# Two-layer decoder trunk on 8 cores: position bias as a factor after the exponential, held-back weight loads, and a new order in the convolution and attention stages

**Profile.** The page is one execution under the profiler, slowest core; times in us unless marked ns, Lnnn a source line. Parts: engine busy times, 40 slices in busy tenths (PEclk is TensorE's granted clock), DMA queues, the critical chain, the costliest instruction groups (busy, mean ns, idle before and its releaser), DMA issues.

```text
span 1586.8 us, 23168 instructions; the slowest of 8 cores (1580.4 to 1586.8 us)
## 1 busy us (share of the span) xinstructions
PE 1496.3 (94%) x8322; PEld 767.3 (48%) x8322; DVE 645.8 (41%) x1148; ACT 407.7 (26%) x723; POOL 148.5 (9%) x278
## 2 busy tenths in 40 slices
PE   1879999999999999999998999998999999999996
PEld 0334554545555555555555344444555555555553
DVE  1775765842243224322376134444224322422257
ACT  2421111331100110011242666663110011011133
POOL 1000001010000000000001122211000000000000
PEclk9999999999999999999999999998999999999998
DMA  9542216442232223222114777674222221322224
GB/s 198 145 79 62 41 25 62 36 67 32 30 41 38 32 30 40 40 30 38 28 21 65 118 109 108 109 111 74 40 36 38 41 36 27 49 32 38 41 60 173
DMA packets 64144, 96.02 MB, mean 61 GB/s; under 512 B 17154, under 2 KB 34050, under 8 KB 64002
## 3 DMA queue, kind: packets, MB, share of 16 engines
q0 software_dynamic: 47888, 70.99, 31.3%
q1 hardware_dynamic: 16146, 23.54, 5.0%
HBM read 153.22 MB, written 14.30 MB: 106 GB/s over the span
## 4 chain that ended last, share of the span: by engine, by line
PE 90%; DVE 4%; DMA 2%; issue 2%; ACT 1%; SPq 1%; DVEq 0%; ACTq 0%; POOLq 0%
PE ps L432 41%; PE ps L412 23%; PE ps L397 11%; PE ps L506 7%; PE ps L535 2%; DVE H L810 1%; DMA X<-xT 1%; PE ps L582 1%; PE ps L540 1%; PE ps L374 1%; PE ps L587 1%; DMA WR<-wp 1%; PE ps L488 1%; SPq L1086 1%; DVE YST L810 1%
## 5 line engine op out<-in xcount | busy, mean ns | idle before, releaser
L432 PE MATMUL ps<-H,WR 128*128 128x448 bf16 (+1 forms) x3520 | 655.9, 348 | 7.8 <-DVE H L810 7.3
L432 PEld LDWEIGHTS ps<-H,WR 128*128 128x128 bf16 x3520 | 341.4, 97 | 321.3 <-issue 16.1
L412 PE MATMUL ps<-SB,WR 128*128 128x448 bf16 (+1 forms) x2080 | 387.5, 347 | 1.3 <-DMA WR<-wp 1.3
L855 DVE TENSOR_TENSOR SB<-SG,ps 128x448 bf16<-128x448 f32 (+1 forms) x220 | 133.7, 608 | 510.3 <-PE ps L432 508.4
L691 ACT ACTIVATE SG<-ps 128x448 f32<-128x448 f32 (+1 forms) x220 | 117.4, 534 | 722.2 <-PE ps L432 722.1
L412 PEld LDWEIGHTS ps<-SB,WR 128*128 128x128 bf16 x2080 | 200.7, 97 | 185.3 <-issue 2.2
L1075 POOL DMA_DIRECT2D WR<-wp x266 | 140.7, 531 | 1344.9 <-PE ps L432 601.1
L841 DVE TENSOR_TENSOR X<-X,ps 128x448 f32<-128x448 f32 (+1 forms) x280 | 167.1, 608 | 163.6 <-PE ps L412 163.2
L397 PE MATMUL ps<-H,WR 128*128 128x448 bf16 (+1 forms) x960 | 195.6, 363 | 13.9 <-DVE H L810 7.6
L397 PEld LDWEIGHTS ps<-H,WR 128*128 128x128 bf16 x960 | 94.7, 99 | 114.7 <-issue 32.4
L661 ACT ACTIVATE SQ<-X 128x448 bf16<-128x448 f32 (+2 forms) x160 | 84.2, 567 | 137.8 <-DVE X L841 98.9
(11 more groups left out here) (98 smaller groups left out, 530.5 us busy)
## 6 DMA issues: line engine op xcount, KB each, us to landing
WR<-wp POOLq DMA_DIRECT2D x234, 256.0 KB, 4.8
X<-xT SPq DMA_DIRECT2D x4, 1792.0 KB, 26.7
WR<-wp POOLq DMA_DIRECT2D x32, 224.0 KB, 3.9
yT<-YST SPq DMA_DIRECT2D x4, 1792.0 KB, 6.3
Bscr<-REP SPq DMA_DIRECT2D x2, 1536.0 KB, 6.5
X<-xT SPq DMA_DIRECT2D x8, 225.0 KB, 13.1
yT<-YST SPq DMA_DIRECT2D x4, 320.0 KB, 3.8
TB<-Bscr POOLq DMA_DIRECT2D x2, 512.0 KB, 16.4
```

The costliest lines, as they stand in the source:

```text
L412: mm = e.matmul(ps[:, b, 0:n], lhsT=w[:, k, :], rhs=src[:, k, c0:c1], start=k == 0, stop=k == npl - 1)
L432: mm = e.matmul(ps[:, b, 0:n], lhsT=w[:, k, :], rhs=H[:, k, c0:c1], start=k == 0, stop=k == NCH - 1)
L855: e.tensor_tensor(out=SB[:, jj, c0:c1], in0=SG[:, SG_NO[l, j, ti] % 3, 0:n], in1=ps[:, bank["up", l, j, ti], 0:n], op=ALU.mult).then_inc(* ...
```

**Timings so far.**

| what | value |
|---|---|
| time of the profiled execution | 1588.35 us |
| its span on the slowest core | 1586.8 us (cores 1580.4 to 1586.8) |
| TensorE busy over the span | 1496.3 us (94%), granted clock 0.982 |
| VectorE, ScalarE, GpSimd busy | 645.8, 407.7, 148.5 us |
| 0 to 40 us | TensorE busy 5.48 of 40, DMA share 0.95 |
| 40 to 80 us | TensorE 35.05, VectorE 30.56 of 40, granted clock 0.91 |
| 80 to 120 us | TensorE 28.43, VectorE 27.31, granted clock 0.91 |
| 120 to 160 us | TensorE 38.63, VectorE 22.78, granted clock 0.92 |
| 840 to 850 us | TensorE 5.52 of 10, VectorE 9.72 |
| 960 to 1000 us (attention) | TensorE 39.43, VectorE 16.41, ScalarE 28.16 of 40 |
| 1060 to 1080 us (end of attention) | TensorE 7.26 and 6.72 of 10 each, granted clock 0.94 and 0.84 |

**Reference program.**

```python
def conv_mixer(h, prev, w_conv_in, conv_w, w_conv_out):
    b, c, xi = jnp.split(h @ w_conv_in, 3, axis=-1)
    u = c * xi
    up = jnp.concatenate([prev, u], axis=1)
    v = conv_w[0] * up[:, 0:T] + conv_w[1] * up[:, 1:T + 1] + conv_w[2] * up[:, 2:T + 2]
    return (b * v) @ w_conv_out, up[:, -2:]

# attention, prompt (blocks of 128, each with the block before it) and sample (cache of 128 keys and 4 new)
logits = einsum(q, k) * ATTN_SCALE + bias      # bias: a T5 table of the distance, per head
logits = where(valid, logits, NEG_INF)         # 0 <= distance <= 128
p = softmax([logits, sink])[..., :-1]
y = einsum(p, v) @ w_o

for i in range(2):                             # layer 0: conv_mixer, layer 1: attention
    x = x + mixer(rms_norm(x, g_mix[i]))
    x = x + (silu(h @ w_gate) * (h @ w_up)) @ w_down     # h = rms_norm(x, g_ffn[i])
y = rms_norm(x, g_final)
```

**Patch.**

- Position bias: the table now holds exp(bias) (zero where masked). The identity matmuls leave the scores; after ScalarE's exponential, VectorE multiplies the probabilities of each half unit (128x1024) by the table. 
- Start: weight pieces 3 to 5 wait for the last chunk of X's first tile, pieces 6 and 7 for X's second tile; X's later tiles come in two halves each. The first norm sums its eight squares by eight matmuls, without the pairs.
- Convolution: one of the three taps goes from VectorE to ScalarE; scales and squares of the next tile are split and put between units; the 16 bias rows go one by one between the units of channels 2 to 7.
- Keys and values: 14 of the 18 value blocks come before the last tile's keys; the bank of the last norm stays out of the PSUM ring for them; ScalarE copies the values out instead of VectorE.
- Attention: the sample unit comes third from the end, and more fills are kept for the last units.

```diff
+V_EARLY = 14
-SAMPLE = len(UNITS)
+SAMPLE = 30
+UNITS.insert(SAMPLE, (17, 0))
...
-    MIX += [("scores", _n)] + [(_what, _n, _kb) for _kb in range(2) for _what in ("exp",)]
+    MIX += [("scores", _n)] + [(_what, _n, _kb) for _kb in range(2) for _what in ("exp", "bias")]
...
-    limit = len(BETWEEN) - 3
-    for n in range(SAMPLE + 1):
+    limit = len(BETWEEN) - 5
+    for n in range(NU):
         out.append(("values", n))
+        if n >= NU - 2:
+            limit = len(BETWEEN) - (3 if n < NU - 1 else 0)
...
         if ahead:
-            out.append(("exp", ahead, 1))
+            out += [("bias", ahead, 0), ("exp", ahead, 1)]
         fill()
+        if ahead:
+            out.append(("bias", ahead, 1))
...
+for _t in range(1, NTL):
+    _next = _t + 1 if _t < NTL - 1 else None
+    CONV.append(("unit", 0, _t, _next))
+    if _next:
+        CONV += [("root", _next), ("scale", _next, 0, 4)]
+    CONV.append(("taps", 0, _t))
...
+    CONV.append(("unit", 1, _t, None))
+    if _next:
+        CONV.append(("scale", _next, 4, 8))
+    CONV.append(("taps", 1, _t))
...
+        CONV += [("unit", _m, _t, None), ("taps", _m, _t)]
+        if _row < 16:
+            CONV.append(("row", _row))
+            _row += 1
...
-            if (ni, ti) == (4, NTL - 1):
+            if ni == 0 or (ni, ti) == (4, NTL - 1):
                 for k in range(NCH):
                     pe.wait_ge(*at("square", ni, ti, k))
...
-        for kind, some in (("wv", range(18)), ("wk", (16, 17))):
...
+        for ti in range(NTL - 1):
+            keys(ti)
+        norm_sums(2, NTL - 1)
+
+        ring[:] = [b for b in range(8) if b != bank["norm", 2, NTL - 1]]
+        for bi in range(V_EARLY):
+            block_rows("wv", bi)
+        ring[:] = list(range(8))
+        keys(NTL - 1)
...
-                for p in range(2):
-                    h0 = 8 * g + 4 * p
-                    e.matmul(ps[:, 2 * kb + p, 0:512], lhsT=IDB[:, :], rhs=TB[:, 1 - kb, h0:h0 + 4, :], start=True, stop=False)
-            for kb in range(2):
...
             for kb in range(2):
-                pe.wait_ge(*at("exp", n, kb))
+                pe.wait_ge(*at("probs", n, kb))
...
+            elif what == "taps":
+                m, ti = a
...
+                act.wait_ge(*at("u", m, ti))
+                for out, shifted in tap_parts(m, ti):
+                    i = e.activation(out=out, in_=shifted[2], func=AF.Copy, scale=CW[:, 16 + m:17 + m])
+                i.then_inc(*done("tap", m, ti))
...
+                e.activation(out=REP[:, hq % 4, :], in_=ps[:, bank["bias", hq], 0:384],
+                             func=AF.Exp, scale=0.125).then_inc(*done("bias_row", hq))
...
+            if what == "bias":
+                n, kb = a
+                dve.wait_ge(*at("exp", n, kb))
+                if n != SAMPLE:
+                    g = UNITS[n][1]
+                    e.tensor_tensor(out=PB[:, n % 2, kb, :, :], in0=PB[:, n % 2, kb, :, :],
+                                    in1=TB[:, 1 - kb, 8 * g:8 * g + 8, :].rearrange("k (p h) q -> k p (h q)", p=2),
+                                    op=ALU.mult).then_inc(*done("probs", n, kb))
...
+            if n == 3:
+                pool.wait_ge(*at("x0_7"))
+            if n == 6:
+                pool.wait_ge(*at("x1_1"))
             if n >= NW:
                 pool.wait_ge(*at(*piece_used(n - NW)))
```

More of the change, by code:

```diff
@@ L49 @@
 UNITS = [(i, g) for i in range(1, 17) for g in range(2)]
-SAMPLE = len(UNITS)
-TILE_FIRST = [next(n for n, (i, g) in enumerate(UNITS) if BLOCKS[i][0] == c0) for c0, c1 in A_o] + [SAMPLE]
-TILE_LAST = [TILE_FIRST[t + 1] - 1 for t in range(NTO - 1)] + [SAMPLE]
-TILE_OF = [max(t for t in range(NTO) if TILE_FIRST[t] <= n) for n in range(SAMPLE)]
+SAMPLE = 30
+UNITS.insert(SAMPLE, (17, 0))
+NU = len(UNITS)
+TILE_FIRST = [next(n for n, (i, g) in enumerate(UNITS) if BLOCKS[i][0] == c0) for c0, c1 in A_o] + [NU]
+TILE_LAST = [TILE_FIRST[t + 1] - 1 for t in range(NTO)]
+TILE_OF = [max(t for t in range(NTO) if TILE_FIRST[t] <= n) for n in range(NU)]
 FILLS = [("q", 0, m) for m in range(NCH)]
@@ L102, in attention_order @@
             out.append(("attn", n))
         fill()
+        if not ahead:
+            out.append(("attn", n))
         if ahead:
-            out.append(("exp", ahead, 1))
+            out += [("bias", ahead, 0), ("exp", ahead, 1)]
         fill()
+        if ahead:
+            out.append(("bias", ahead, 1))
         if 5 * (n + 1) > 2 * n_fill:
             fill()
-    limit = len(BETWEEN)
     while n_fill < len(BETWEEN):
         fill()
-    out.append(("attn", SAMPLE))
     return out
 MIX += attention_order()
[L121 to L125, removed]
@@ L126 @@
-for _m in range(2, NCH):
-    CONV += [("unit", (_m, _si)) for _si in range(NTL)]
-CONV_UNITS = [a for what, a in CONV if what == "unit"]
+CONV = [("square", 0, 0, 8), ("sum", 0), ("root", 0), ("scale", 0, 0, 8),
+        ("unit", 0, 0, None), ("square", 1, 0, 4), ("taps", 0, 0), ("square", 1, 4, 8),
+        ("unit", 1, 0, 1), ("root", 1), ("scale", 1, 0, 8), ("taps", 1, 0), ("square", 2, 0, 8)]
+for _t in range(1, NTL):
[4 more added lines that the diff above has]
+    CONV.append(("taps", 0, _t))
+    if _t < NTL - 2:
+        CONV.append(("square", _t + 2, 0, 4))
+    CONV.append(("unit", 1, _t, None))
+    if _next:
+        CONV.append(("scale", _next, 4, 8))
+    CONV.append(("taps", 1, _t))
+    if _t < NTL - 2:
+        CONV.append(("square", _t + 2, 4, 8))
+    if _t == 1:
+        CONV.append(("consts",))
+    if _t == 2:
+        CONV.append(("prep",))
@@ L131 @@
+_row = 0
+for _m in range(2, NCH):
+    for _t in range(NTL):
+        CONV += [("unit", _m, _t, None), ("taps", _m, _t)]
+        if _row < 16:
+            CONV.append(("row", _row))
+            _row += 1
+CONV_UNITS = [(step[1], step[2]) for step in CONV if step[0] == "unit"]
 PIECES = []
@@ L336, in sq, with tap_parts @@
         return (SQO, SQO2) if ni == 3 else (SQ, SQ2)
+    def tap_parts(m, ti):
+        c0, c1 = T_in[ti]
+        z0, zt1 = max(c0, 2), min(c1, C_S0)
+        vt = CONV_UNITS.index((m, ti)) % 2
+        parts = [(VT[:, vt, 0:zt1 - z0], [UB[:, m % 2, z0 - 2 + j:zt1 - 2 + j] for j in range(3)])]
+        if c1 > C_S0:
+            parts.append((VT[:, vt, zt1 - z0:zt1 - z0 + 64].rearrange("p (b t) -> p b t", t=4),
+                          [US[:, m % 2, :, j:j + 4] for j in range(3)]))
+        return parts
     def tensor_program(e):
@@ L375, in norm_sums, with bias_row, conv_in @@
             mm.then_inc(*done("square_sum", ni, ti))
[L377 to L388, removed]
+        def bias_row(hq):
+            b = take(("bias_row", hq))
+            bank["bias", hq] = b
+            pe.wait_ge(*at("constp", 1))
+            pe.wait_ge(*at("rel_lo"))
+            v = hq // 4
+            head = 8 * (v // 2) + 2 * (hq % 4) + v % 2
+            for part in (EHI, ELO):
+                mm = e.matmul(ps[:, b, 0:384], lhsT=part[:, head:head + 1].to_broadcast([128, 128]), rhs=OHB[:, :],
+                              start=part is EHI, stop=part is ELO)
+            mm.then_inc(*done("bias_ps", hq))
+        def conv_in(m, ti, inside):
             c0, c1 = T_in[ti]
@@ L399, in conv_in @@
                 mm.then_inc(*done("cin_ps", m, ti, which))
+                if which == 1 and inside is not None:
+                    norm_sums(0, inside)
         def project_add(kind, ready, src, tiles, key, npl, ti, ms, ws, between=None):
@@ L450, in ffn @@
                 norm_sums(4, NTL - 1)
-        for what, a in CONV:
+        for what, *a in CONV:
             if what == "sum":
-                norm_sums(0, a)
-            elif what == "prep":
-                bias_rows()
+                norm_sums(0, *a)
+            elif what == "row":
+                bias_row(*a)
             elif what == "unit":
@@ L467, in tensor_program, with keys @@
         ffn(0, A_x, (1, NTL - 1), 2)
-        w = weight("wk")
-        for ti, (c0, c1) in enumerate(A_x):
+        def keys(ti):
+            c0, c1 = A_x[ti]
             n = c1 - c0
-            if ti == NTL - 1:
-                norm_sums(2, ti)
             b = take(("kp_same", 1, ti), ("kp_moved", 1, ti))
             bank["kp", ti] = b
+            w = weight("wk")
             for k in range(NCH):
@@ L480, in tensor_program, with block_rows @@
             mm.then_inc(*done("kp_ps", ti))
-        for kind, some in (("wv", range(18)), ("wk", (16, 17))):
+        def block_rows(kind, bi):
+            b0, b1 = BLOCKS[bi]
+            b = take((kind + "_out", bi))
+            bank[kind, bi] = b
             w = weight(kind)
[L483 to L490, removed]
+            for k in range(NCH):
+                mm = e.matmul(ps[:, b, 0:128], lhsT=H[:, k, b0:b1], rhs=w[:, k, :], start=k == 0, stop=k == NCH - 1)
+            mm.then_inc(*done(kind + "_ps", bi))
+        for ti in range(NTL - 1):
[6 more added lines that the diff above has]
+        keys(NTL - 1)
+        for bi in range(V_EARLY, 18):
```

(146 more changed lines are left out.)

30 lines of the change are left out of this document (11 added, 19 removed).

**Predicted.** The prediction took TensorE to bound the kernel nearly everywhere, busy 94% of the span. Its terms, 11 + 4 + 11 + 4 + 28 - 5 + 3 = 56 us, gave 1533 us from 1589, between 1517 and 1552.

**Outcome.** Run time went down by 4.0%.

The changed kernel took 1525.5 us against 1588.6 us for the kernel before (the median of four executions now; the first three gave 1589.25): ratio 0.9602, 95% interval 0.9583 to 0.9621, 63 us less. The profiled execution took 1525.56 us, its span on the slowest core 1524.0 us. Times of undisturbed executions alone are compared here; a few executions, of the kernel before and of changed ones, ran 2 to 11% longer with one die or both at a lower clock.

What follows compares the result with a forecast made beforehand.

Steps and rivals of the forecast that it cites:

- TensorE bounds the kernel: Whole kernel: TensorE is busy 94% of the span, so time is gained where it works less or idles less.
- Identity matmuls 28 us: Attention: the 128 identity matmuls leave TensorE, which has no idle time there; 28 us less.
- 5 us of new waits on VectorE: Attention: some waits of the values for VectorE come back, taking 5 us off the gain.
- The multiplication at 0.65 us, with VectorE having room: Attention: 66 multiplications of about 0.65 us, 43 us in all; VectorE goes from 16 to about 28 us in 40.
- the feared case: Attention: multiplication takes twice the estimate, each unit waits 3 us; attention loses 100 us, time about 1630 us; chance of slower 0.04.
- The sample unit's new place 3 us of idle time: End of attention: the sample's new place gains 3 us of the 6 idle there.
- Earlier start 11 us: Start: five weight pieces held back behind X's first tile, about 9.8 us of all engines; with pairs gone, 11 us less.
- Bias rows spread, 11 us: Convolution: bias rows stop TensorE for 3.7 and 5.5 us and lower its clock; spread out, 11 us less.
- VectorE's shorter work between the first tiles: Until about 100 us: TensorE wins about 8 us of idle time, against some 4 us for 20 more sum matmuls; net 4 us.
- Keys and values 4 us: Keys and values: the last tile's keys wait 4.3 us for the norm; 14 value blocks fill that, 4 us less.
- The sum of 56 us: Whole kernel: all gains less the new waits, 56 us, from 1589 to 1533 us.

**Why the prediction was right.**

It said 1533 us, from 1517 to 1552; the kernel took 1525.5 us. **The main cause: TensorE set the pace of attention, and 132 matmuls of 512 columns were taken off it.** With them put back in place of the multiplication, attention took 223.9 us against 196.5 us, and the kernel 28 to 30 of the 63 us more. The other half came from the input projections of the convolution (16.6 us, of which 9.9 by spreading the bias rows), the start (8.1), keys and values (6.2), the new order in attention (3.3) and the output projection (1.7).

- **TensorE bounds the kernel, so time comes from its work and its idle time: right.** It lost 38.1 us of busy time and 24.7 us of idle time, 62.8 us together. That the two add up to the difference of the spans holds for any engine; the proof is the matmuls put back.
- **Identity matmuls 28 us, less 5 us of new waits on VectorE: right in kind, the net 4.4 us too small.** Put back, they cost 27.4 us: 31.4 us of busy time, less 3.9 us of idle time. With zero matmuls added beside the multiplication, 28.7 us of busy time brought 24.9 us; idle time given back was 3.8 us. So the waits had the right size, but they were other ones: the prediction had the values wait for VectorE's products, and none of TensorE's waits in attention was for one. What grew were waits for copies of queries, pairs of squares and the sample unit's outputs.
- **The multiplication at 0.65 us, with VectorE having room: right.** It took 686 ns. Doubling it lengthened attention by 10.9 us for 42.4 us of VectorE's time. So the feared case, a multiplication of twice the estimate that costs 100 us, would have cost about 11.
- **The sample unit's new place 3 us of idle time: right in size, in part by luck.** With the identity matmuls back, attention was 3.3 us shorter than before the change. But TensorE's idle time fell by only 1.8 us (11.2 to 9.4); the other 1.5 us are busy time of the same matmuls, at a mean granted clock of 0.99 in place of 0.98. The new place was not tried apart from the projections kept for the last units.
- **Earlier start 11 us: too large.** The first matmul came 8.1 us earlier. The estimate took the DMA time of the held-back weights by their share of bytes, 9.8 us, and that was right: the weight queue took 9.4 us less of the engines before the last square. The step that failed is to count all of it as gained: later tiles of X used 2.6 us of it, and 1 us stayed unused, so the last square came 5.8 us earlier (24.73 against 30.49 us). The dropped pairs took another 2.3 us off the chain behind it, where about 1 us had been counted.
- **Bias rows spread, 11 us: right within about a microsecond, though not in its parts.** In one block they lengthened the stretch by 9.9 us: 5.4 us of idle time of TensorE, where 9.2 us of waits had been counted, and 4.4 us of busy time at a lower clock (0.97 in place of 0.99 over the stretch), where the remaining 2 or so of the 11 us had been.
- **VectorE's shorter work between the first tiles (no pairs, a tap less, against 20 more sum matmuls), net 4 us: too small, and one part of it wrong.** The input projections gained 16.6 us, so 6.7 us remain beside the rows, nearly all idle time of TensorE (18.3 us before, 12.0 with the rows in one block). The tap on ScalarE shows 0.4 us of it. The rest is by difference: pairs, split scales, the new order and the copies of the caches, which now come later, were not taken apart.
- **Keys and values 4 us: too small; 6.2 us measured.** Only the wait was counted. The timelines of TensorE, before and after, show the rest:

```profile
842.48 0.92 PE L374 MATMUL ps<-SQ,ONES 128*128 128x448 bf16 x4
847.66 4.67 PE L479 MATMUL ps<-H,WR 128*128 128x448 bf16 x8 [4.26 <-DVE H L810]
```

```profile
818.11 0.61 PE L528 MATMUL ps<-WR,H 128*128 128x128 bf16 x8 [0.17 <-issue]
819.31 0.61 PE L528 MATMUL ps<-WR,H 128*128 128x128 bf16 x8 [0.59 <-DVE KP L1029]
820.62 5.52 PE L528 MATMUL ps<-WR,H 128*128 128x128 bf16 x96 [0.70 <-DVE KP L1029]
825.98 1.68 PE L518 MATMUL ps<-H,WR 128*128 128x448 bf16 x8
```

The last tile's eight key matmuls not only waited 4.26 us: each then waited for its own scaled chunk, 4.67 us for all eight against 1.68 us when all chunks are ready. Together that is 7.2 us, of which 1.5 us came back as waits of the value blocks (0.17, 0.59 and 0.70 us); 0.4 us of the 6.2 is not accounted for. This part was read from the traces and not tried alone.

The sum of 56 us fell 7 us short of 63: attention's matmuls, VectorE's work in the convolution and keys and values gained 2 to 4 us more than forecast, and the output projection 1.7 us that were not forecast at all and that no run explains; the start gained 3 us and the bias rows 1 us less. That errors of both signs partly cancelled is luck; that the largest term was sound is not.

**What to carry to other kernels.**

Where one engine is busy nearly all of a stage, move its work to an engine with room, even if the work there takes longer in sum: 43.7 us of VectorE's time bought 27 us. Price it by the time that consecutive instructions are apart, and price the new work by doubling it. When one load is held back behind another, see what else is queued: here later tiles of X took part of the room that the weights had left. A wait for a first chunk can be followed by a slow pass over the other chunks, as at the last tile's keys here; count both, and a gap that is filled gives back both.

**What the runs showed of the hardware that wasn't expected.**

Matmuls of 128x512 in a row stood further apart than their columns suggest. A pair of units of the kernel with zero matmuls, from one sum of the sink (the matmul that adds it to the softmax's denominator) to the next but one, and the same pair of the changed kernel, in the timelines of TensorE:

```profile
885.52 0.38 PE L639 MATMUL ps<-ESR,ESEL 128*64 128x512 bf16 x2
885.83 1.04 PE L589 MATMUL ps<-TB,ZB 128*128 128x512 bf16 x4
886.80 0.61 PE L594 MATMUL ps<-SB,KP 64*128 64x512 bf16 x4
...
897.65 0.38 PE L639 MATMUL ps<-ESR,ESEL 128*64 128x512 bf16 x2
```

```profile
876.55 0.38 PE L632 MATMUL ps<-ESR,ESEL 128*64 128x512 bf16 x2
...
886.75 0.38 PE L632 MATMUL ps<-ESR,ESEL 128*64 128x512 bf16 x2
```

12.13 us with eight such matmuls and 10.20 us without them: 0.24 us each, at a granted clock of 1.00, and 0.97 us from the first of four to the scores behind them. The prediction had counted 0.22 us. The Trainium skill ("TensorE: Matmul & The Clock Gate", "Back-to-back issue gap") gives 518 cycles for 512 columns as the gap of a matmul by itself, about 216 ns at 2.4 GHz; the trace has some 27 ns more for each, and no run here shows why.
